# Stick-breaking heads in pairs, with the mask added by a matmul and the breaks in two fp32r passes

## The chip, the cores and the metric

The kernel runs on one core of one Trainium2 chip. The metric is the device time of one execution in microseconds (us), median over runs. Engines: TensorE (PE), VectorE (DVE), ScalarE (ACT), GpSimd (POOL) and the queue engine SyncE (SP).

## The reference, cut to what matters

Two blocks of layers over 256 tokens of width 1024. The first block is an HGRN2 layer and a forgetting-attention layer. The second is a sparse-attention layer with a feed-forward, then the layer of this change, stick-breaking attention with 16 heads of 64, and another feed-forward. The time of all of it counts; the change is in stick-breaking attention:

```python
def stick_breaking_attention(q, k, v):
    def block(args):
        strict = key_pos[None, :] < q_pos[:, None]
        z = jnp.einsum('bthd,bshd->bhts', qb, k).astype(jnp.float32) * (HEAD_DIM_2 ** -0.5)
        brk = jnp.where(strict, jax.nn.softplus(z), 0.0)
        later = jnp.pad(brk[..., 1:], ((0, 0), (0, 0), (0, 0), (0, 1)))
        remain = lax.cumsum(later, axis=3, reverse=True)
        log_a = jax.nn.log_sigmoid(z) - remain
        a = jnp.where(strict, jnp.exp(log_a), 0.0).astype(v.dtype)
        o = jnp.einsum('bhts,bshd->bthd', a, v)
```

Its inputs q, k, v are `h @ w_qkv`, its output goes through `w_out` and is added to x.

## The kernel before, in words

**Dense work.** Weights come in pieces of 1 MB on SP's queue into three slots (L1242). Each piece is two halves. ACT rounds a half to fp32r into `w_hi` (L1271), DVE writes the remainder as fp32r into `w_lo` (L1592), and PE multiplies activations, split the same way, in three fp32r products (L646, L647, L650 for features; L709, L710, L714 for output halves, 12 matmuls of 512 columns). There are four slots of halves, so ACT and DVE run up to four halves ahead; `advance(upto)` makes them, and `unit_of` calls it before it waits for a PSUM unit. PSUM banks 0 to 3 are dense units, 4 to 7 belong to the attention stages.

**The attention stage.** Keys lie on partitions and queries on the free axis. A head's scores are 384 columns: key block 0 by 256 queries, key block 1 by the later 128. A head takes these steps:

1. `z_scores` (PE, L1176, L1178): two fp32 matmuls with 64 rows, on array rows 0-63 for even heads and 64-127 for odd ones.
2. Abs, Exp, Ln on ACT (L1561 to L1563), and max(z, 0) plus that on DVE (L2029): softplus, the breaks.
3. POOL sets the two diagonal blocks' masked entries to zero with an affine select (L566).
4. `minus_breaks` (PE, L1185 to L1187): three fp32 matmuls with constant triangles add the negative sum of later breaks to z in the same bank.
5. Exp on ACT (L1555); another affine select on POOL (L560).
6. `weighted_values` (PE, L1200, L1201): two fp32 matmuls, 64 columns wide, into bank 7, partitions 0-63 or 64-127 by the head's parity.
7. After each odd head DVE copies bank 7 to `o_full` (L2036), and POOL splits it in high and low part (`split_output`, L508 and L511) for the output matmul.

Scores rotate over banks 4, 5 and 6. PE's loop over i (L1205) does the breaks of head i-2, the values of head i-3, the scores of head i, and then one dense half: for i below 12 a half of the remaining q and k projections, after that a half of the output projection, which waits for POOL's split. ACT, DVE and POOL have loops of their own in a written order; nothing plans them. ACT fetches queries (`take_queries`), DVE keys (`take_keys`, L2014) when a projection unit is full.

**Other places of note.** The index scores of the sparse attention (L1057) are fp32 matmuls with 64 rows, four heads in a row, alternating between the two row halves. The value projection there (L1070 to L1072) has fp32r matmuls of 128 columns. At the end of the stage `add_y` on DVE adds the result to x, after it has made the next low parts. At the start, SP loads c and the identity and ones (L1235, L1236), then the weights; PE turns c with the identity, ACT takes silu, and DVE sums the modulation weights with it (L1672). The other constants come on POOL's queue (L502).

Of the kernel before, what the change touches and what calls it, by code (L numbers as in the profile page):

```python
# [124 lines left out]
def build(nc, a, const, mask, out):  # L125
# [7 lines left out]
    with ExitStack() as ctx:  # L133
# [16 lines left out]
        f_pick = sb("f_pick", [48, HA], F32R)  # L150
        big = sb("big", [P, 5, ARRAY])
# [3 lines left out]
        cst = sb("cst", [P, const.shape[1]])  # L155
        att_mask = sb("att_mask", [P, 2, P], I32)
        cols = sb("cols", [P, 256])
        small = sb("small", [P, 256])
        work = sb("work", [P, 3584])

        ident, ones, ones64 = cst[:, 0:128], cst[:, 128:256], cst[:, 256:384]
        neg_after, neg_ones = cst[:, 384:512], cst[:, 512:640]
        causal = cst[:, 640:1024]
        chunk_go = cst[:, 1024:1280]
        inv_count = cst[:, 1280:1344].rearrange("p (g t) -> p g t", g=4)
# [180 lines left out]
        for name in ("sig_ready ln_ready scan_ready exp_ready spread_ready spread_exp kin_ready "  # L346
# [8 lines left out]
                     "up_silu g_full g_hi sb_z sb_ln sb_soft sb_masked sb_log sb_exp sb_sel sb_o sb_out"  # L355
# [104 lines left out]
        def sb_ln_t(i):  # L460
            return work[:, (i % 2) * S3:(i % 2) * S3 + S3]

        def sb_brk(i):
            return work[:, (2 + i % 3) * S3:(2 + i % 3) * S3 + S3]

        def sb_prob(i):
            return work[:, (5 + i % 3) * S3:(5 + i % 3) * S3 + S3]
# [23 lines left out]
        def _(pool):  # L491
            pool.memset(vec_rows[1], 0.0).then_inc(pool_chain, 1)
# [9 lines left out]
            pool.dma_start(cst[:, 256:], const[:, 256:]).then_inc(masks_in, 16)  # L502
# [73 lines left out]
        def _(pe):  # L576
# [590 lines left out]
            def z_scores(h):  # L1167

                if h % 4 == 0:
                    wait_read(pe, f"od_q{h // 4}", 0)  # L1170
                    wait_read(pe, f"od_k{h // 4}", 0)
                if h >= 3:
                    pe.wait_ge(st("sb_exp"), h - 2)
                rows = slice(HD2 * (h % 2), HD2 * (h % 2) + HD2)
                bank = ps[:, 4 + h % 3, :]
                pe.matmul(bank[:, 0:T], odk[rows, h // 2, 0:P], odq[rows, h // 2, :], start=True, stop=False,  # L1176
                          skip_group_check=True)
                pe.matmul(bank[:, T:S3], odk[rows, h // 2, P:T], odq[rows, h // 2, P:T], start=False, stop=False,  # L1178
                          skip_group_check=True).then_inc(st("sb_z"), 1)

            def minus_breaks(h):

                pe.wait_ge(st("sb_masked"), h + 1)
                bank, b = ps[:, 4 + h % 3, :], sb_brk(h)
                pe.matmul(bank[:, 0:T], neg_after, b[:, 0:T], start=False, stop=False, skip_group_check=True)  # L1185
                pe.matmul(bank[:, P:T], neg_ones, b[:, T:S3], start=False, stop=False, skip_group_check=True)
                pe.matmul(bank[:, T:S3], neg_after, b[:, T:S3], start=False, stop=True, skip_group_check=True)\  # L1187
                    .then_inc(st("sb_log"), 1)

            def weighted_values(h):  # L1190
                pe.wait_ge(st("sb_sel"), h + 1)
                if h == 0:
                    wait_read(pe, "od_v", 3)
                    wait_read(pe, "od_v", 2)
                if h % 2 == 0 and h >= 2:
                    pe.wait_ge(st("sb_out"), h // 2)
                rows = slice(HD2 * (h % 2), HD2 * (h % 2) + HD2)
                bank, pr = ps[rows, 7, :], sb_prob(h)
                vh = lambda s: odv[:, s, h * HD2:(h + 1) * HD2]
                pe.matmul(bank[:, 0:T], vh(0), pr[:, 0:T], start=True, stop=False)  # L1200
                pe.matmul(bank[:, P:T], vh(1), pr[:, T:S3], start=False, stop=True).then_inc(st("sb_o"), 1)  # L1201

            pe.wait_ge(x_done, 16)
            bank = None
            for i in range(HO + 3):  # L1205
                if 2 <= i < HO + 2:
                    minus_breaks(i - 2)
                if i >= 3:
                    weighted_values(i - 3)
                if i < HO:  # L1210
                    z_scores(i)
                if i < 12:
                    if i % 2 == 0:
                        bank = open_unit(f"od_{'qk'[i // 2 % 2]}{1 + i // 4}")
                        s = next_half("od_in")
                        used(s, features(bank[:, 0:T], s, SELF))
                    else:
                        s = next_half("od_in")
                        close_unit(features(bank[:, T:2 * T], s, SELF), s)
                        used(s)  # L1220
                else:
# [33 lines left out]
        def _(act):  # L1255
            def link(ins):
                then("act", act, ins)
# [291 lines left out]
            for i in range(HO + 2):  # L1549
                if i >= 2:  # L1550
                    h = i - 2
                    act.wait_ge(st("sb_log"), h + 1)
                    if h >= 3:
                        act.wait_ge(st("sb_o"), h - 2)
                    act.activation(sb_prob(h), ps[:, 4 + h % 3, 0:S3], ACT.Exp).then_inc(st("sb_exp"), 1)  # L1555
# [530 lines left out]
```

## Time and profile before

| what | us |
|---|---|
| median of 3 runs | 1337.49 (1335.97 to 1373.87) |
| the profiled execution | 1334.04 |
| its span in the profile | 1332.3 |
| TensorE busy | 1245.0 |
| VectorE busy | 785.6 |
| ScalarE busy | 613.4 |
| GpSimd busy | 107.6 |

The span is the time from the first to the last instruction of the profiled execution; the execution has 1.7 us around it. Busy times of engines overlap, so they don't add up to the span. A matmul's record is from its start to its last result, longer than the distance between the starts of two matmuls in a stream.

### The profile page before, as it was taken

To read this page: it belongs to the slowest core of one execution; us is meant where nothing else is said; L and a number is where in the kernel's file an instruction comes from. 1 tells how busy PE (TensorE), PEld (TensorE's weight loads), DVE (VectorE), ACT (ScalarE), POOL (GpSimd) and SP (SyncE) were. 2 spreads that over 40 slices of the span, in tenths; PEclk is the share of its full clock that TensorE was granted. 3 is DMA by queue.
4 is the path that set the end of the run, shared out by engine and by line. 5 is a ranking of instruction groups with operands and counts; after the bars stand their busy time and mean duration, and the time that the engine had idled before them with its cause. 6 is when DMAs were issued, how large, how long until landed. Compare 5 with 4: busy or idle time off the path is not lost.

```text
span 1332.3 us, 21042 instructions
## 1 busy us (share of the span) xinstructions
PE 1245.0 (93%) x8609; PEld 1139.1 (85%) x8609; DVE 785.6 (59%) x1245; ACT 613.4 (46%) x950; POOL 107.6 (8%) x172
## 2 busy tenths in 40 slices
PE   2899999998989899999998699999999999899998
PEld 2889989876789899887888479999989887899997
DVE  7888987654595354555546756555554433655554
ACT  2557623433455354554444335434453654544442
POOL 0200000031030000112100410000000133000000
PEclk9999999999999999999989589999999999999999
DMA  9896779402557465322522054555545322555552
GB/s 328 293 307 190 253 249 313 165 1 85 184 175 215 124 213 165 124 91 69 170 92 72 32 177 141 190 189 189 190 158 171 114 96 76 176 173 183 186 189 95
DMA packets 164880, 219.94 MB, mean 165 GB/s; under 512 B 5868, under 2 KB 135696, under 8 KB 164784
## 3 DMA queue, kind: packets, MB, share of 16 engines
q1 hardware_dynamic: 163984, 216.82, 50.3%
q0 software_dynamic: 800, 1.77, 0.4%
q8 instruction: 69, 1.13, 0.4%
q14 instruction: 27, 0.22, 0.0%
HBM read 217.53 MB, written 1.05 MB: 164 GB/s over the span
## 4 chain that ended last, share of the span: by engine, by line
PE 74%; DVE 12%; DMA 6%; ACT 6%; issue 2%; SPq 0%; ACTq 0%; DVEq 0%
PE ps L646 12%; PE ps L650 11%; PE ps L647 11%; PE ps L709 5%; PE ps L714 5%; PE ps L710 5%; DMA raw_weights<-in_a_w_in 4%; DVE w_lo L1592 4%; PE ps L687 3%; PE ps L682 3%; PE ps L683 3%; DVE acc L1674 2%; ACT w_hi L1271 1%; PE ps L962 1%; PE ps L907 1%
## 5 line engine op out<-in xcount | busy, mean ns | idle before, releaser
L1592 DVE TENSOR_TENSOR w_lo<-raw_weights,w_hi 128x1024 fp32r<-128x1024 f32 x348 | 423.7, 1228 | 282.3 <-ACT w_hi L1271 280.7
L1271 ACT ACTIVATE w_hi<-raw_weights 128x1024 fp32r<-128x1024 f32 x348 | 362.8, 1054 | 415.5 <-PE ps L714 110.6
L646 PE MATMUL ps<-act_hi,w_hi 128*128 128x256 f32 x1616 | 405.6, 289 | 3.8 <-ACT w_hi L1271 3.8
L647 PE MATMUL ps<-act_lo,w_hi 128*128 128x256 f32 x1616 | 397.4, 283 | 0.0
L646 PEld LDWEIGHTS ps<-act_hi,w_hi 128*128 128x128 f32 x1616 | 310.4, 192 | 12.1 <-issue 8.5
L647 PEld LDWEIGHTS ps<-act_lo,w_hi 128*128 128x128 f32 x1616 | 310.7, 192 | 3.3 <-issue 2.4
L650 PE MATMUL ps<-act_hi,w_lo 128*128 128x256 f32 x1616 | 228.0, 284 | 7.1 <-DVE w_lo L1592 7.1
L650 PEld LDWEIGHTS ps<-act_hi,w_lo 128*128 128x128 f32 x1616 | 209.2, 193 | 8.0 <-DVE w_lo L1592 7.9
L709 PE MATMUL ps<-w_hi,act_hi 128*128 128x512 f32 x320 | 126.7, 396 | 2.5 <-DVE work L1777 1.9
L710 PE MATMUL ps<-w_hi,act_lo 128*128 128x512 f32 x320 | 125.4, 392 | 0.0
L714 PE MATMUL ps<-w_lo,act_hi 128*128 128x512 f32 x320 | 86.9, 392 | 0.0
L1674 DVE SCALAR_TENSOR_TENSOR acc<-raw_weights,small,acc 128x512 f32<-128x512 f32 x112 | 84.1, 751 | 4.1 <-DMA raw_weights<-in_mod_w 0.5
L682 PE MATMUL ps<-w_hi,act_hi 128*128 128x256 f32 x320 | 81.0, 289 | 5.0 <-DVE big L1822 3.4
L683 PE MATMUL ps<-w_hi,act_lo 128*128 128x256 f32 x320 | 80.6, 288 | 0.0
L709 PEld LDWEIGHTS ps<-w_hi,act_hi 128*128 128x128 f32 x320 | 60.4, 189 | 16.1 <-DVE work L1777 2.3
L714 PEld LDWEIGHTS ps<-w_lo,act_hi 128*128 128x128 f32 x320 | 60.6, 190 | 12.8
L710 PEld LDWEIGHTS ps<-w_hi,act_lo 128*128 128x128 f32 x320 | 60.5, 189 | 11.8
L508 POOL CAST act_hi<-work 128x256 fp32r<-128x256 f32 x44 | 26.6, 604 | 519.2 <-DVE work L1782 255.9
L682 PEld LDWEIGHTS ps<-w_hi,act_hi 128*128 128x128 f32 x320 | 62.9, 197 | 6.1 <-DVE big L1822 4.2
L683 PEld LDWEIGHTS ps<-w_hi,act_lo 128*128 128x128 f32 x320 | 63.0, 197 | 0.2 <-issue 0.2
L1531 ACT ACTIVATE work<-ps 128x256 f32<-128x256 f32 x44 | 16.9, 385 | 68.3 <-PE ps L650 68.2
L687 PE MATMUL ps<-w_lo,act_hi 128*128 128x256 f32 x320 | 45.8, 287 | 0.3 <-DVE w_lo L1592 0.3
(258 smaller groups left out, 1421.4 us busy)
## 6 DMA issues: line engine op xcount, KB each, us to landing
raw_weights<-in_ffn_w SPq DMA_DIRECT2D x66, 1024.0 KB, 5.2
raw_weights<-in_a_w_in SPq DMA_DIRECT2D x32, 1024.0 KB, 6.1
raw_weights<-in_mod_w SPq DMA_DIRECT2D x24, 1024.0 KB, 5.9
raw_weights<-in_kv_w SPq DMA_DIRECT2D x16, 1024.0 KB, 5.6
raw_weights<-in_b_w_in SPq DMA_DIRECT2D x16, 1024.0 KB, 5.4
raw_weights<-in_od_w_qkv SPq DMA_DIRECT2D x12, 1024.0 KB, 5.2
raw_weights<-in_kv_mod_w SPq DMA_DIRECT2D x8, 1024.0 KB, 5.8
raw_weights<-in_a_w_out SPq DMA_DIRECT2D x8, 1024.0 KB, 5.0
```

The costliest lines, as they stand in the source:

```text
L646: pe.matmul(dst, wh[:, k, :], act_hi[:, base + k, :], start=(k == 0), stop=False)
L647: pe.matmul(dst, wh[:, k, :], act_lo[:, base + k, :], start=False, stop=False)
L650: ins = pe.matmul(dst, wl[:, k, :], act_hi[:, base + k, :], start=False, stop=(k == KD - 1))
L682: pe.matmul(dst, act_hi[:, base + k, tok], wh[:, k, :], start=(k == 0), stop=False)
L683: pe.matmul(dst, act_lo[:, base + k, tok], wh[:, k, :], start=False, stop=False)
L687: ins = pe.matmul(dst, act_hi[:, base + k, tok], wl[:, k, :], start=False, stop=(k == KD - 1))
L709: pe.matmul(dst, act_hi[:, chunk, tok], wh[:, cols_], start=first, stop=False)
L710: pe.matmul(dst, act_lo[:, chunk, tok], wh[:, cols_], start=False, stop=False)
L714: ins = pe.matmul(dst, act_hi[:, chunk, tok], wl[:, cols_], start=False, stop=last)
L1271: act.activation(half_view(w_hi, s), HALVES[s][2], ACT.Copy).then_inc(hi_done, 1)
L1592: dve.tensor_tensor(half_view(w_lo, s), HALVES[s][2], half_view(w_hi, s).bitcast(F32), ALU.subtract).then_inc(lo_done, 1)
L1674: ins = dve.scalar_tensor_tensor(out=acc[:, m % 2, :], in0=w[:, k, :], scalar=c, in1=acc[:, m % 2, :], op0=ALU.mult, op1=ALU.add)
```

## The change

The heads go in pairs of one even and one odd head, each with its own score bank (4 and 5, or 6 and 7). The mask is no affine select any more: ahead of the scores, an fp32r matmul of the identity with a triangle of -1e30 writes both diagonal blocks. The breaks are written twice by DVE, in fp32 and rounded to fp32r, POOL subtracts the two for a low part, and PE adds them in two fp32r passes. The values of a pair go back into the pair's score banks, and DVE copies them in two halves. PE's order per pair is: values of the pair before last, a dense half, breaks of the last pair, scores of this pair, a dense half. The constant matrices are loaded as fp32r, all on POOL's queue.

```diff
+        cst_r = sb("cst_matrices", [P, 5 * P], F32R)
+        cst = sb("cst_rows", [P, const.shape[1] - 5 * P])
...
+        sb_ln_t, sb_brk = ([work[:, (n + e) * S3:(n + e + 1) * S3] for e in range(2)] for n in (0, 2))
+        sb_brk_hi, sb_brk_lo = ([work_r[:, (n + e) * S3:(n + e + 1) * S3] for e in range(2)] for n in (4, 2))
+        sb_prob = [work[:, (6 + e) * S3:(7 + e) * S3] for e in range(2)]
+        far_r = big_r[:, 2 * ARRAY:2 * ARRAY + P]
+
+        def diagonal_blocks(v):
+            return v.rearrange("p (b t) -> p b t", b=3)[:, 0:3:2, :]
+
+        def sb_bank(h):
+            return ps[:, 4 + h % 4, :]
...
+            pool.dma_start(cst_r[:, 0:256], const[:, 0:256].bitcast(F32R)).then_inc(ident_in, 16)
...
-            pool.dma_start(cst[:, 256:], const[:, 256:]).then_inc(masks_in, 16)
+            pool.dma_start(cst_r[:, 256:], const[:, 256:640].bitcast(F32R)).then_inc(masks_in, 16)
+            pool.dma_start(cst[:, :], const[:, 640:]).then_inc(masks_in, 16)
...
-            for i in range(HO + 3):
-                if 2 <= i < HO + 2:
-                    pool.wait_ge(st("sb_exp"), i - 1)
-                    part = sb_prob(i - 2).rearrange("p (b t) -> p b t", b=3)[:, 0:3:2, :]
-                    pool.affine_select(out=part, in_=part, compare_op=ALU.is_gt, fill=0.0, base=0,
-                                       pattern=[[0, 2], [1, P]], channel_multiplier=-1).then_inc(st("sb_sel"), 1)
-                if i < HO:
-
-                    pool.wait_ge(st("sb_soft"), i + 1)
-                    part = sb_brk(i).rearrange("p (b t) -> p b t", b=3)[:, 0:3:2, :]
-                    pool.affine_select(out=part, in_=part, compare_op=ALU.is_gt, fill=0.0, base=0,
-                                       pattern=[[0, 2], [1, P]], channel_multiplier=-1).then_inc(st("sb_masked"), 1)
-                if i >= 4 and i % 2 == 0:
-                    c = (i - 4) // 2
+            pool.wait_ge(st("ds_split"), HE // 2)
+            pool.tensor_scalar(far_r, causal[:, 0:P], -1.0, FAR, ALU.is_ge, ALU.mult).then_inc(st("sb_far"), 1)
+            for p in range(HO // 2 + 2):
+                if p < HO // 2:
+                    for h in (2 * p, 2 * p + 1):
+                        pool.wait_ge(st("sb_soft"), h + 1)
+                        pool.tensor_tensor(sb_brk_lo[h % 2], sb_brk[h % 2], sb_brk_hi[h % 2].bitcast(F32), ALU.subtract)\
+                            .then_inc(st("sb_lo"), 1)
+                if 1 <= p <= HO // 2:
+                    c = p - 1
                     split_output(c, o_full[:, c % 2, :], st("sb_out"), st("sb_split"), OUT2 + c)
...
+            def z_scores(p):
+                if p % 2 == 0:
+                    wait_read(pe, f"od_q{p // 2}", 0)
+                    wait_read(pe, f"od_k{p // 2}", 0)
+                if p >= 2:
+                    pe.wait_ge(st("sb_out"), p - 1)
+                pair = [(sb_bank(h), slice(HD2 * (h % 2), HD2 * (h % 2) + HD2)) for h in (2 * p, 2 * p + 1)]
+                for bank, _ in pair:
+                    pe.matmul(diagonal_blocks(bank[:, 0:S3]), ident_r,
+                              far_r.rearrange("p (b t) -> p b t", b=1).to_broadcast([P, 2, P]),
+                              start=True, stop=False, skip_group_check=True)
+                for bank, rows in pair:
+                    pe.matmul(bank[:, 0:T], odk[rows, p, 0:P], odq[rows, p, :], start=False, stop=False,
+                              skip_group_check=True)
+                for bank, rows in pair:
+                    ins = pe.matmul(bank[:, T:S3], odk[rows, p, P:T], odq[rows, p, P:T], start=False, stop=False,
+                                    skip_group_check=True)
+                ins.then_inc(st("sb_z"), 1)
+            def minus_breaks(p):
+                for h in (2 * p, 2 * p + 1):
+                    bank = sb_bank(h)
+                    pe.wait_ge(st("sb_lo"), h + 1)
+                    for b in (sb_brk_hi[h % 2], sb_brk_lo[h % 2]):
+                        pe.matmul(bank[:, 0:T], neg_after_r, b[:, 0:T], start=False, stop=False, skip_group_check=True)
+                        pe.matmul(bank[:, P:T], neg_ones_r, b[:, T:S3], start=False, stop=False, skip_group_check=True)
+                        ins = pe.matmul(bank[:, T:S3], neg_after_r, b[:, T:S3], start=False,
+                                        stop=(b is sb_brk_lo[h % 2]), skip_group_check=True)
+                    ins.then_inc(st("sb_log"), 1)
+            def weighted_values(p):
+                pe.wait_ge(st("sb_exp"), 2 * p + 2)
+                if p == 0:
                     wait_read(pe, "od_v", 3)
                     wait_read(pe, "od_v", 2)
+                heads = [(h, sb_bank(h)[HD2 * (h % 2):HD2 * (h % 2) + HD2, :], sb_prob[h % 2])
+                         for h in (2 * p, 2 * p + 1)]
+                for h, bank, pr in heads:
+                    pe.matmul(bank[:, 0:T], odv[:, 0, h * HD2:(h + 1) * HD2], pr[:, 0:T], start=True, stop=False)
+                for h, bank, pr in heads:
+                    ins = pe.matmul(bank[:, P:T], odv[:, 1, h * HD2:(h + 1) * HD2], pr[:, T:S3], start=False, stop=True)
+                ins.then_inc(st("sb_o"), 1)
+            def dense_half(i):
                 if i < 12:
+                    s = next_half("od_in")
                     if i % 2 == 0:
+                        od_bank[0] = open_unit(f"od_{'qk'[i // 2 % 2]}{1 + i // 4}")
+                        used(s, features(od_bank[0][:, 0:T], s, SELF))
                     else:
+                        close_unit(features(od_bank[0][:, T:2 * T], s, SELF), s)
                         used(s)
+                elif i < 19:
                     if i == 12:
                         pe.wait_ge(unit_free["a"], before("a", unit[0] - 1))
                         pe.wait_ge(unit_free["v"], before("v", unit[0] - 1))
                     pe.wait_ge(st("sb_split"), i - 11)
                     out_half("od_out", OUT2 + i - 12, i == 12, False)
+            pe.wait_ge(x_done, 16)
+            pe.wait_ge(st("sb_far"), 1)
+            od_bank = [None]
+            for p in range(HO // 2 + 2):
+                if p >= 2:
+                    weighted_values(p - 2)
+                dense_half(2 * p)
+                if 1 <= p <= HO // 2:
+                    minus_breaks(p - 1)
+                if p < HO // 2:
+                    z_scores(p)
+                dense_half(2 * p + 1)
             pe.wait_ge(st("sb_split"), 8)
             out_half("od_out", OUT2 + 7, False, True)
             norm(5)
...
-            sp.dma_start(cst[:, 0:256], const[:, 0:256]).then_inc(ident_in, 16)
...
+            last_v = unit_half[FIRST["od_v"] + 3]
+            for p in range(HO // 2 + 1):
+                if p % 2 == 1 and p < 6:
+                    take_queries(1 + p // 2)
+                advance(last_v + NSPLIT + 2 * p - 1)
+                if p >= 1:
+                    for h in (2 * p - 2, 2 * p - 1):
+                        act.wait_ge(st("sb_log"), h + 1)
+                        if p >= 2:
+                            act.wait_ge(st("sb_o"), p - 1)
+                        act.activation(sb_prob[h % 2], sb_bank(h)[:, 0:S3], ACT.Exp).then_inc(st("sb_exp"), 1)
+                if p < HO // 2:
+                    act.wait_ge(st("sb_z"), p + 1)
+                    for h in (2 * p, 2 * p + 1):
+                        e = h % 2
+                        if p >= 1:
+                            act.wait_ge(st("sb_soft"), h - 1)
+                        link(act.activation(sb_ln_t[e], sb_bank(h)[:, 0:S3], ACT.Abs))
+                        link(act.activation(sb_ln_t[e], sb_ln_t[e], ACT.Exp, scale=-1.0))
+                        act.activation(sb_ln_t[e], sb_ln_t[e], ACT.Ln, bias=1.0).then_inc(st("sb_ln"), 1)
+                    advance(last_v + NSPLIT + 2 * p)
...
-            dve.wait_ge(masks_in, 32)
+            dve.wait_ge(masks_in, 48)
...
+            last_v = unit_half[FIRST["od_v"] + 3]
+            for p in range(HO // 2 + 2):
+                if p % 2 == 0 and 0 < p <= 6:
+                    take_keys(p // 2)
+                if p >= 2:
+                    c = p - 2
+                    dve.wait_ge(st("sb_o"), c + 1)
+                    if c >= 2:
+                        dve.wait_ge(st("sb_split"), c - 1)
+                    dve.tensor_copy(o_full[0:HD2, c % 2, :], sb_bank(2 * c)[0:HD2, 0:T])
+                    dve.tensor_copy(o_full[HD2:P, c % 2, :], sb_bank(2 * c + 1)[HD2:P, 0:T]).then_inc(st("sb_out"), 1)
+                if p < HO // 2:
+                    advance(last_v + NSPLIT + 2 * p - 1)
+                    for h in (2 * p, 2 * p + 1):
+                        e = h % 2
+                        dve.wait_ge(st("sb_ln"), h + 1)
+                        if p >= 1:
+                            dve.wait_ge(st("sb_log"), h - 1)
+                        dve.scalar_tensor_tensor(out=sb_brk[e], in0=sb_bank(h)[:, 0:S3], scalar=0.0, in1=sb_ln_t[e],
+                                                 op0=ALU.max, op1=ALU.add)
+                        dve.scalar_tensor_tensor(out=sb_brk_hi[e], in0=sb_bank(h)[:, 0:S3], scalar=0.0, in1=sb_ln_t[e],
+                                                 op0=ALU.max, op1=ALU.add).then_inc(st("sb_soft"), 1)
+                    advance(last_v + NSPLIT + 2 * p)
```

## Rows read from the trace of the kernel before

**Rows 1.** The page's table of engines: busy time, share of the span, instructions.

```profile
PE 1245.0 (93%) x8609; PEld 1139.1 (85%) x8609; DVE 785.6 (59%) x1245; ACT 613.4 (46%) x950; POOL 107.6 (8%) x172
```

**Rows 2.** Windows, the changed stretch: length, each engine's busy time, granted clock, DMA share, GB/s.

```profile
1031.90:1126.70 94.80, 94.80 (x586) 80.50 (x585) 33.33 (x43) 53.12 (x88) 26.67 (x46) 1.00 0.30 99
```

**Rows 3.** Waits of 1028 to 1135 us: waiter, releaser, total, times, longest.

```profile
PEld ps L1176 <- ACT work L1555: 1.7, 10, 0.2
```

**Rows 4.** Timeline, PE: one head (start, duration, engine, line, shapes, xcount).

```profile
1050.03 0.59 PE L1185 MATMUL ps<-work,cst 128*128 128x256 f32 x2
...
1051.00 0.65 PE L1200 MATMUL ps<-work,big 128*64 128x256 f32 x2
...
1051.79 0.70 PE L1176 MATMUL ps<-big 64*128 64x256 f32 x2
...
1052.64 0.39 PE L646 MATMUL ps<-act_hi,w_hi 128*128 128x256 f32 x1
...
1052.86 0.28 PE L647 MATMUL ps<-act_lo,w_hi 128*128 128x256 f32 x1
...
1055.62 0.59 PE L1185 MATMUL ps<-work,cst 128*128 128x256 f32 x2
```

**Rows 5.** Timeline, PE: fp32r matmuls of 128 columns.

```profile
699.03 0.27 PE L1072 MATMUL ps<-w_lo,act_hi 128*128 128x128 f32 x1
699.14 0.27 PE L1070 MATMUL ps<-w_hi,act_hi 128*128 128x128 f32 x1
```

**Rows 6.** Index scores L1057 on PE: one window of it, then the timeline.

```profile
694.14:694.17 0.03, 0.03 (x2) 0.03 (x2) 0.50 0.00 0
...
694.14 1.80 PE L1057 MATMUL ps<-big 64*128 64x128 f32 x16
695.87 0.39 PE L646 MATMUL ps<-act_hi,w_hi 128*128 128x256 f32 x1
```

**Rows 7.** Timeline, ACT, DVE and POOL beside [rows 4].

```profile
1050.88 0.68 DVE L2014 COPY big<-ps 128x512 f32<-128x512 f32 x1
...
1052.74 0.49 ACT L1561 ACTIVATE work<-ps 128x384 f32<-128x384 f32 x1 [1.15 <-PE ps L1178]
...
1054.38 0.56 DVE L2029 SCALAR_TENSOR_TENSOR work<-ps,work 128x384 f32<-128x384 f32 x1 [2.81 <-ACT work L1563]
...
1055.33 1.23 DVE L1592 TENSOR_TENSOR w_lo<-raw_weights,w_hi 128x1024 fp32r<-128x1024 f32 x1
1055.36 1.45 POOL L508 CAST act_hi<-work 128x256 fp32r<-128x256 f32 x1
```

**Rows 8.** Timeline, an output half of the stretch and its tail.

```profile
1118.33 0.50 PE L709 MATMUL ps<-w_hi,act_hi 128*128 128x512 f32 x1
...
1118.92 0.40 POOL L508 CAST act_hi<-work 128x256 fp32r<-128x256 f32 x1 [0.32 <-DVE work L2036]
...
1119.40 0.74 POOL L511 TENSOR_TENSOR act_lo<-work,act_hi 128x256 fp32r<-128x256 f32 x1
...
1121.18 0.59 PE L1185 MATMUL ps<-work,cst 128*128 128x256 f32 x2
...
1126.78 0.42 DVE L2036 COPY work<-ps 128x256 f32<-128x256 f32 x1 [7.93 <-PE ps L1201]
...
1127.12 5.35 DVE L1592 TENSOR_TENSOR w_lo<-raw_weights,w_hi 128x1024 fp32r<-128x1024 f32 x4
...
1128.68 1.57 POOL L511 TENSOR_TENSOR act_lo<-work,act_hi 128x256 fp32r<-128x256 f32 x1
...
1130.31 0.50 PE L709 MATMUL ps<-w_hi,act_hi 128*128 128x512 f32 x1 [0.58 <-POOL act_lo L511]
```

**Rows 9.** Timeline, the start, then a DMA issue: xcount, KB, us to landing.

```profile
1.23 0.35 SPq L1236 DMA_DIRECT2D cst<-shape_constants  x1
...
6.98 0.49 DVE L1672 TENSOR_SCALAR acc<-raw_weights,small 128x512 f32<-128x512 f32 x1 [6.06 <-DMA raw_weights<-in_mod_w]
...
work<-in_ev_k_norm_g POOLq DMA_DIRECT2D x2, 0.2 KB, 5.8
```

More of the change, by code:

```diff
@@ L150, in build @@
         f_pick = sb("f_pick", [48, HA], F32R)
+        with nc.sbuf_tensor("big_rounded", [P, 5 * ARRAY], F32R) as big_r:
+            pass
         big = sb("big", [P, 5, ARRAY])
@@ L158, in build @@
         small = sb("small", [P, 256])
+        with nc.sbuf_tensor("work_rounded", [P, 3584], F32R) as work_r:
+            pass
         work = sb("work", [P, 3584])
[L161 to L165, printed above, removed]
+        ident_r, ones_r, ones64_r, neg_after_r, neg_ones_r = (cst_r[:, n * P:(n + 1) * P] for n in range(5))
+        ident, ones = ident_r.bitcast(F32), ones_r.bitcast(F32)
+        ones64, neg_after, neg_ones = ones64_r.bitcast(F32), neg_after_r.bitcast(F32), neg_ones_r.bitcast(F32)
+        causal = cst[:, 0:384]
+        chunk_go = cst[:, 384:640]
+        inv_count = cst[:, 640:704].rearrange("p (g t) -> p g t", g=4)
         def grid(n, heads=HA):
@@ L1165, in _ @@
                 project_tokens("od_v", "od_in", SELF)
[L1167 to L1188, printed above, removed]
@@ L1190, in weighted_values @@
-            def weighted_values(h):
-                pe.wait_ge(st("sb_sel"), h + 1)
-                if h == 0:
+            def z_scores(p):
[16 more added lines that the diff above has]
+                ins.then_inc(st("sb_z"), 1)
@@ L1193, in weighted_values @@
+            def weighted_values(p):
+                pe.wait_ge(st("sb_exp"), 2 * p + 2)
+                if p == 0:
                     wait_read(pe, "od_v", 3)
                     wait_read(pe, "od_v", 2)
[L1195 to L1211, printed above, removed]
+                heads = [(h, sb_bank(h)[HD2 * (h % 2):HD2 * (h % 2) + HD2, :], sb_prob[h % 2])
+                         for h in (2 * p, 2 * p + 1)]
@@ L1220, in _ @@
                         used(s)
-                else:
+                elif i < 19:
                     if i == 12:
@@ L1548, in _ @@
                     .then_inc(unit_free["a"], 1)
[L1549 to L1555, printed above, removed]
-                if i < HO:
-                    act.wait_ge(st("sb_z"), i + 1)
-                    if i >= 2:
-                        act.wait_ge(st("sb_soft"), i - 1)
-                    link(act.activation(sb_ln_t(i), ps[:, 4 + i % 3, 0:S3], ACT.Abs))
-                    link(act.activation(sb_ln_t(i), sb_ln_t(i), ACT.Exp, scale=-1.0))
-                    act.activation(sb_ln_t(i), sb_ln_t(i), ACT.Ln, bias=1.0).then_inc(st("sb_ln"), 1)
-                    advance(unit_half[FIRST["od_v"] + 3] + i + NSPLIT)
-                if i < 12 and i % 4 == 2:
-                    take_queries(1 + i // 4)
+            last_v = unit_half[FIRST["od_v"] + 3]
[19 more added lines that the diff above has]
+                    advance(last_v + NSPLIT + 2 * p)
             advance(first_half[AT[("w1", 1, 0)]] + 1)
@@ L2020, in _ @@
                 dve.tensor_copy(odv[:, 1, (u // 2) * HALF:(u // 2 + 1) * HALF], bank).then_inc(unit_free["v"], 1)
-            for i in range(HO + 3):
-                if i < HO:
-                    advance(unit_half[FIRST["od_v"] + 3] + i + NSPLIT - 1)
-                    if i < 13 and i % 4 == 0 and i > 0:
-                        take_keys(i // 4)
-                    dve.wait_ge(st("sb_ln"), i + 1)
-                    if i >= 3:
-                        dve.wait_ge(st("sb_log"), i - 2)
-                    dve.scalar_tensor_tensor(out=sb_brk(i), in0=ps[:, 4 + i % 3, 0:S3], scalar=0.0, in1=sb_ln_t(i),
-                                             op0=ALU.max, op1=ALU.add).then_inc(st("sb_soft"), 1)
-                if i >= 4 and i % 2 == 0:
-                    h = i - 3
-                    dve.wait_ge(st("sb_o"), h + 1)
-                    if h >= 4:
-                        dve.wait_ge(st("sb_split"), h // 2 - 1)
-                    dve.tensor_copy(o_full[:, (h // 2) % 2, :], ps[:, 7, 0:T]).then_inc(st("sb_out"), 1)
+            last_v = unit_half[FIRST["od_v"] + 3]
```

14 lines of the change are left out of this document (1 added, 13 removed).

## The prediction

> **What bounds the kernel now.** First I read the table of engines and the 40 slices: TensorE (PE) is busy for 93% of the span [rows 1]. Then I cut out the stretch that the change touches, from the first z matmul at 1031.90 us to the next-to-last output half at 1126.70: 94.8 us, all of it covered by PE, at granted clock 1.00 (2.4 GHz), with DVE busy 33 us, ScalarE (ACT) 53, GpSimd (POOL) 27 and the DMA engines at 0.30 [rows 2]. So the stretch is bound by what PE streams, and a change is worth what it takes off PE's stream, unless it makes PE wait. The view of waits agrees: the others wait for PE and for each other, and the longest entry in which PE waits is 1.7 us in total [rows 3].
>
> A full profiled execution is 1334.04 us (span 1332.3, 1.7 around it); the median of the runs shown is 1337.49, 3.45 higher. The sum below is a difference, so I apply it to both: to 1334.04 for the profile, to 1337.49 for the predicted time. About 2% (27 us) is what a measurement of this kernel tells from no change; the whole stretch is 95 us, of which dense work is more than half, so most outcomes lie within it.
>
> **One head before, on PE** [rows 4]. minus_breaks takes 1050.03 to 1051.00 = 0.97 us, weighted_values to 1051.79 = 0.79, z_scores to 1052.64 = 0.85. An fp32 matmul appears as two passes, each 0.21 for 256 columns and 0.11 for 128, so one head's 384 columns stream in 0.64. The rest is the change of tile shape (128x128 to 128x64 to 64x128 and back): 0.85 less 0.64 leaves 0.21, some 0.10 ahead of the new shape's first pass and some 0.11 in it. The first dense matmul after a change is also slow (0.22 to the next instead of 0.12): 0.10 more. Over the stretch: 16 x (0.97+0.79+0.85) + 19 x 0.10 = 43.7. Check: 94.8 less 12 dense halves of 2.88 (24 x 0.12) and 6 output halves of 2.75 (1118.33 to 1121.18 less 0.10, [rows 8]) is 43.7 too.
>
> **The breaks in fp32r.** Each head goes from three fp32 matmuls (six passes) to six fp32r ones: high and low part, 256+128+128 columns each. Is an fp32r matmul of 128 columns slow? The token projection at 699 us has exactly these (128x128 weights, 128 columns): starts 0.11 apart [rows 5]; 256 columns have 0.12 [rows 4]. So 2 x (0.12+0.11+0.11) = 0.68 a head, 10.9 in all.
>
> **The mask.** A new fp32r matmul of 256 columns per head (identity against -1e30, read with step zero, written in two blocks): no row has that pattern. Below it can't beat 0.11, above I take an fp32 matmul of 256 columns, 0.43. I take 0.12, since the columns and type are the dense ones: 1.9 for 16, range 1.8 to 6.9. Then comes the change to 64x128: 8 x 0.10 = 0.8. In exchange POOL loses 32 affine selects.
>
> **z in pairs.** Now the matmuls of two heads stand side by side on array rows 0-63 and 64-127, into different banks. Do they run together? At 694 us the index scores do the same for four heads with no wait between: 16 passes from 694.14 to the next dense start at 695.87 = 1.73 us, where four heads in series need 4 x 0.64 = 2.6 and the change; the first 0.03 us already holds two of them, begun together, at clock 0.50 (1.2 GHz) [rows 6]. So heads in opposite row halves overlap. A pair at best costs what one head did, 0.85; in series 0.85+0.64 = 1.49. Perfect twos would take 1.3 and the change, 1.5, somewhat less than the 1.73 (part of it at the lower clock), so I take 0.85+0.12 = 0.97: 7.8 for eight pairs (6.8 to 11.9).
>
> **Values in pairs.** The weights are 128x64, and the two heads write PSUM rows 0-63 and 64-127. No row of before shows two column tiles next to each other with different data. Bounds: 0.79+0.10 (it now follows a dense half, so a change of shape stands ahead of it) = 0.89 and 0.89+0.64 = 1.53; I take 1.01, by the nearest row, the z-like one: 8.1 (7.1 to 12.2). The Trainium skill (TensorE: Matmul & The Clock Gate, "Measured speedup vs the span model") gives three packed column tiles 2.38 times the speed; by it a pair would take somewhat over half of its series, which is an estimate from that page and no run here shows it.
>
> **Changes of shape.** Per pair 6 become 4. Those into z and values are counted above; the slow first dense matmul comes 16 times instead of 19: 1.6.
>
> Sum after: 10.9+1.9+0.8+7.8+8.1+1.6 = 31.1 against 43.7: 12.6 us less. A pair's period falls from 11.17 (two of 1055.62-1050.03 = 5.59) to about 9.6.
>
> **Does anything else become late?** I lay a steady pair on a clock S that starts where PE has streamed z of pair p, with durations of [rows 7]. ACT: Abs at S+0.2, three steps 1.6 per head, so the second head's Ln ends at S+3.3; then one or two high parts of weights. DVE: the breaks are now computed twice (fp32 and rounded), 2 x 0.56 per head; the first head is done at S+2.9, the second at S+4.4. That is 8.9 us more DVE work over the stretch, hidden while DVE has room (33 us of 95). POOL's subtraction for the low part: 256 columns take 0.73 alone, so 384 about 1.07 (estimate): head one S+4.0, head two S+5.5. But at S+4.3 DVE starts a weight low part, and beside such an instruction POOL's cast took 1.45 instead of 0.40 [rows 7, 8]: it ran on only when DVE's was over. So head two is ready at S+6.6. PE wants it after dense (3.1), values (1.0), dense (3.1) and the first head's breaks (0.7): S+7.9. That is 1.3 of cover; without it each us late costs 8 us in all. The Trainium skill (GPSIMD Engine Reference, the table row on SBUF interfaces) says that POOL contends with DVE instructions in a 2-port mode or with two SBUF inputs; by it the breaks and the output copies, which read PSUM, leave POOL alone, and the sum stays.
> The second wait: z of the pair after needs the outputs copied and, in pairs 2, 4 and 6, new keys. DVE then does low part (to S+5.5), another low part that the key unit asks for (S+6.8), keys 0.68 (S+7.4), two copies of 0.41 (S+8.1). PE asks at S+8.6. Cover 0.5; if gone, it costs that excess three times. Exp: both heads are done 1 us after the breaks, PE asks 4 us after. At the ends: in the output halves (2.85) the first cover falls to about 0.9. Weights: ACT makes the halves two ahead as before.
> Tail: now the chain goes values, copy (0.41), four weight low parts on DVE, residual add, and PE waits 0.6 us for POOL's last split [rows 8]. The copy becomes two: 0.4 us later.
> Start: the identity moves from SP's queue to POOL's, which delays it (a small one of POOL's took 5.8 to land). Two short steps of PE and ACT stand between it and DVE's first sum, which starts at 6.98 when its weights land, so it may land up to about 6. SP's weight DMAs go out 0.4 earlier [rows 9], of which I count 0.3 as gain (0 to 0.4; if the identity lands later than 6, a loss of the excess). The masks' DMA becomes two, one issue more on POOL, long ahead of the scans that use it.
>
> Total: -12.6 + 0.4 - 0.3 = -12.5: the profiled execution 1321.5, the median 1325.0.
>
> **Rivals.**
> 1. Column tiles don't overlap, row tiles do: +0.52 x 8 = +4.2, 1329.2. For it: no row shows column tiles together. Against: rows do for the other direction.
> 2. Neither overlaps, for instance because two-pass fp32 matmuls in alternation block each other: +8.3, 1333.3, so that the pairs do little of what they seem to. Against: [rows 6] had fp32 in two passes too.
> 3. The other side: POOL's low part is late and PE stands before the second head's breaks. The gain of 1.6 a pair is used up when it ends at S+9.5. If POOL gets no turn before DVE's whole run ends (S+8.1) and its subtraction is then stretched like the cast (1.07+1.2), it ends at S+10.4: 2.5 x 8 = 20 lost, less 12.5: 1345. For it: the stretched cast, and 1.57 us for a subtraction in the tail. Against: that tail subtraction got in between four back-to-back DVE instructions [rows 8], so POOL waits for one, not for the run.
>
> **Chances.** Forecast 0.70, rival 1 0.17, rival 2 0.07, rival 3 0.06. The range: down to perfect overlap of both (-2 us) and the early start, and some us for run to run, 1319; up to rival 2's 1333. Faster by over 2% would need 27 us, more than perfect overlap gives (14.5): 0.02 for something unseen. Slower by over 2% needs rival 3 at nearly twice its price: 0.03. Within: 0.95.
>
> **What would show it.** In the profile after: breaks 0.68 a head, no 0.2 gaps for their 128-column matmuls; the mask's two matmuls 0.12 each; z and values of a pair starting in twos and 0.9 to 1.0 each; a period of 9.6; no PE idle in the stretch; POOL's second low part stretched to about 2; tail wait 1.0 instead of 0.6. Wrong would be: values near 1.5 (rival 1), PE waiting for POOL ahead of the breaks (rival 3) or for DVE's output copy ahead of the mask, a mask matmul of 0.2 or more (+1.3 or more).

## The result, and the profile after

The change makes the kernel faster by a little: the median is 1333.22 us against 1337.09, and the ratio of the kernel after to the kernel before is 0.9957 with a 95% interval of 0.9937 to 0.9978, so 3 to 8 us less, well under 2%. The forecast was 12.5 us less (median 1325.0); 1333.22 lies just above the upper end of its range, 1333. Some executions of either kernel take some 20 us or more longer, the first profiled one after the change among them (1360.09 us, granted clock 0.50 from 250 to 300 us, far ahead of the stage), so the ratio is taken over the others alone, and the rows below are from a second profile of the same kernel, 1330.98 us for the execution, span 1329.1.

To leave the rest of the program out, I measure the stage from the first matmul of the norm ahead of it to the first of the norm behind it. Before, these stand at 992.53 and 1136.04 us, a distance of 143.5:

```profile
992.53 0.68 PE L773 MATMUL ps<-big,x 128*128 128x128 f32 x4 [0.55 <-DVE big L1605]
...
1136.04 4.15 PE L773 MATMUL ps<-big,x 128*128 128x128 f32 x32 [2.71 <-DVE big L1605]
```

After:

```profile
994.14 4.15 PE L779 MATMUL ps<-big,x 128*128 128x128 f32 x32 [0.55 <-DVE big L1626]
```

```profile
1126.00 0.50 PE L715 MATMUL ps<-w_hi,act_hi 128*128 128x512 f32 x1 [0.70 <-POOL act_lo L521]
...
1131.86 5.32 PE L779 MATMUL ps<-big,x 128*128 128x128 f32 x31 [2.84 <-DVE big L1626]
```

(Timeline of PE: start, duration, engine, line, operation, names, shapes, xcount, and in brackets the idle time ahead and its releaser.) That is 137.7, so the stage takes 5.8 us less. The part of the kernel ahead of the stage takes 1.6 us more (994.14 against 992.53). The kernels below are all the same there, and their profiles lie anywhere between 991.5 and 997.4, so nothing shows this to be an effect of the change. The part behind takes 1.0 us more (span less the second norm's start: 197.2 against 196.3), and this one belongs to the change. All of it lies in the norm itself (window; length, PE's busy time, granted clock, DMA share, GB/s; before, then after):

```profile
1136.04:1140.20 4.16, 4.07 (x32) 1.00 0.30 95
...
1131.86:1137.20 5.34, 5.34 (x32) 0.68 0.19 60
```

From the norm's first matmul to the next dense one it is 6.46 us, at a lower clock, and 5.48 before. PE stood for 2.84 us ahead of the norm, and for 2.71 before the change. The part behind is 197.2 to 197.6 us in all four profiles with this tail (both of the changed kernel, e_keys3, e_late_keys), and 196.2 to 196.3 in the five kernels below whose stop there is only 1.7 us. So the whole gain in the profiles is 5.8 less 1.0 = 4.8 us.

Now one pair, where [rows 4] had one head (timeline of PE, the pair from 1062.87 on):

```profile
1062.87 0.28 PE L1199 MATMUL ps<-work_rounded,cst_matrices 128*128 128x256 f32 x1
...
1064.19 0.45 PE L1182 MATMUL ps<-big_rounded,cst_matrices 128*128 128x256 f32 x2
1064.56 0.70 PE L1186 MATMUL ps<-big 64*128 64x256 f32 x4
1065.10 0.39 PE L1189 MATMUL ps<-big 64*128 64x128 f32 x4
1065.42 0.39 PE L652 MATMUL ps<-act_hi,w_hi 128*128 128x256 f32 x1
...
1068.48 0.65 PE L1213 MATMUL ps<-work,big 128*64 128x256 f32 x4
1068.97 0.39 PE L1215 MATMUL ps<-work,big 128*64 128x128 f32 x4
1069.28 0.39 PE L652 MATMUL ps<-act_hi,w_hi 128*128 128x256 f32 x1
...
1072.25 0.28 PE L1199 MATMUL ps<-work_rounded,cst_matrices 128*128 128x256 f32 x1
```

Breaks of both heads take 1062.87 to 1064.19 = 1.32, 0.66 a head (0.97 before). The two mask matmuls and the change of shape take 0.37. The scores of the pair, x4 in one entry that is hardly longer than the x2 of one head, take 1064.56 to 1065.42 = 0.86; the values 1068.48 to 1069.28 = 0.80. One head had 0.85 and 0.79 [rows 4]. So two heads now cost what one did, and the period is 9.38 against 2 x 5.59 = 11.18.

But not all pairs are like this. The windows of two pairs, of a standstill and of the output half behind it (length; busy time of PE, weight loads, DVE, ACT and POOL; granted clock; DMA share; GB/s):

```profile
1052.70:1062.87 10.17, 9.59 (x80) 8.73 (x79) 6.49 (x12) 6.33 (x11) 4.61 (x5) 1.00 0.36 108
1062.87:1072.25 9.38, 9.38 (x80) 8.63 (x79) 5.23 (x7) 5.86 (x10) 4.57 (x4) 1.00 0.36 116
1088.80:1092.99 4.19, 0.07 (x3) 0.03 (x1) 4.19 (x5) 1.24 (x2) 1.92 (x1) 0.86 0.32 84
1092.99:1098.24 5.25, 5.25 (x12) 4.10 (x13) 0.65 (x2) 0.00 (x0) 1.14 (x2) 0.50 0.32 133
```

The pair of 1052.7 has PE busy for 9.59 of 10.17 us. The third window, 4.19 us, holds the last 0.07 us of the values; then PE stands still for 4.12 us, in which DVE is busy all the time. The output half behind it runs at granted clock 0.50 (1.2 GHz) throughout and takes 5.25 us; the next but one, at full clock, takes 2.90 (1104.71 to 1107.61). Who waits (waiter, releaser, us, times, longest):

```profile
PE ps L715 <- issue: 4.1, 1, 4.1
...
PE ps L1182 <- DVE work L2052: 1.2, 2, 0.6
```

What DVE does meanwhile is what answers to [rows 7]:

```profile
1087.78 1.01 POOL L572 TENSOR_TENSOR work_rounded<-work,work_rounded 128x384 fp32r<-128x384 f32 x1 [3.70 <-DVE work_rounded L2062]
...
1088.00 0.65 PE L1213 MATMUL ps<-work,big 128*64 128x256 f32 x4
...
1088.18 0.56 DVE L2060 SCALAR_TENSOR_TENSOR work<-ps,work 128x384 f32<-128x384 f32 x1 [0.47 <-ACT work L1586]
...
1088.48 0.39 PE L1215 MATMUL ps<-work,big 128*64 128x128 f32 x4
1088.65 0.55 DVE L2062 SCALAR_TENSOR_TENSOR work_rounded<-ps,work 128x384 fp32r<-128x384 f32 x1
1089.13 3.16 DVE L1613 TENSOR_TENSOR w_lo<-raw_weights,w_hi 128x1024 fp32r<-128x1024 f32 x2
1089.28 1.92 POOL L572 TENSOR_TENSOR work_rounded<-work,work_rounded 128x384 fp32r<-128x384 f32 x1 [0.49 <-DVE work_rounded L2062]
...
1092.21 0.68 DVE L2035 COPY big<-ps 128x512 f32<-128x512 f32 x1
1092.81 0.40 DVE L2051 COPY work<-ps 64x256 f32<-64x256 f32 x1
...
1092.99 0.77 PE L715 MATMUL ps<-w_hi,act_hi 128*128 128x512 f32 x1 [4.12 <-issue]
```

L715 at 1092.99 is the first half of the output projection. It follows the values (L1213, L1215) at once and waits for the last keys: the output accumulates in banks 0 to 3, and one of them still holds the last key unit until DVE has copied it (L2035 at 1092.21). DVE comes to that copy only after the breaks of both heads (to 1089.2) and two weight low parts (L1613 x2, 3.16 us). PE could have begun at 1088.9. The line says "issue" because no record shows this release; I read it from the copy's end at about 1092.9 and the start at 1092.99, and e_keys3 and e_late_keys below test it.

### The profile page after: what moved, and what is told of

It is laid out like the page before. It is cut to its first block, busy times and chain, and to the rows that moved or that the text cites. A ratio compares the mean times of both kernels' runs of the same rounds, so it can differ in the third digit from the quotient of the medians.

```text
span 1358.3 us, 21072 instructions
## 1 busy us (share of the span) xinstructions
PE 1265.8 (93%) x8625; PEld 1157.6 (85%) x8625; DVE 800.1 (59%) x1269; ACT 612.8 (45%) x950; POOL 117.3 (9%) x159
## 4 chain that ended last, share of the span: by engine, by line
PE 73%; DVE 12%; DMA 7%; ACT 5%; issue 2%; SPq 0%; ACTq 0%; DVEq 0%
PE ps L652 11%; PE ps L656 10%; PE ps L653 10%; PE ps L715 5%; PE ps L716 5%; PE ps L720 5%; DMA raw_weights<-in_a_w_in 5%; DVE w_lo L1613 4%; PE ps L693 3%; PE ps L689 3%; PE ps L688 3%; DVE acc L1695 2%; PE ps L859 2%; ACT w_hi L1289 1%; PE ps L870 1%
## 5 line engine op out<-in xcount | busy, mean ns | idle before, releaser
L1613 DVE TENSOR_TENSOR w_lo<-raw_weights,w_hi 128x1024 fp32r<-128x1024 f32 x348 | 426.8, 1239 | 278.2 <-ACT w_hi L1289 276.8
L652 PEld LDWEIGHTS ps<-act_hi,w_hi 128*128 128x128 f32 x1616 | 310.3, 192 | 15.7 <-issue 12.6
L715 PE MATMUL ps<-w_hi,act_hi 128*128 128x512 f32 x320 | 128.2, 401 | 6.6 <-issue 4.1
L715 PEld LDWEIGHTS ps<-w_hi,act_hi 128*128 128x128 f32 x320 | 61.2, 191 | 20.8 <-issue 4.8
L518 POOL CAST act_hi<-work 128x256 fp32r<-128x256 f32 x44 | 23.6, 535 | 557.8 <-DVE work L1803 287.1
L572 POOL TENSOR_TENSOR work_rounded<-work,work_rounded 128x384 fp32r<-128x384 f32 x16 | 23.6, 1475 | 296.1 <-DVE work_rounded L2062 296.1
```

Source lines behind the costliest of these rows:

```text
L652: pe.matmul(dst, wh[:, k, :], act_hi[:, base + k, :], start=(k == 0), stop=False)
L715: pe.matmul(dst, act_hi[:, chunk, tok], wh[:, cols_], start=first, stop=False)
L1613: dve.tensor_tensor(half_view(w_lo, s), HALVES[s][2], half_view(w_hi, s).bitcast(F32), ALU.subtract).then_inc(lo_done, 1)
```

## The experiments

All are compared with the kernel before on the same chip; e_fp32, e_z_apart, e_in_turn and e_best ran on another chip than the first four. All are within 2% of the kernel before. "Stage" is the distance between the two norms as above (143.5 before, 137.7 after the change).

| run | ratio to before (95%) | stage, us |
|---|---|---|
| after_again | 0.9970 (0.9948 to 0.9992) | 137.7 |
| e_keys3 | 0.9924 (0.9901 to 0.9946) | 132.0 |
| e_late_keys | 0.9980 (0.9960 to 1.0001) | 138.3 |
| e_order | 0.9891 (0.9871 to 0.9912) | 129.4 |
| e_fp32 | 0.9908 (0.9874 to 0.9942) | 132.1 |
| e_z_apart | 0.9951 (0.9922 to 0.9979) | 136.2 |
| e_in_turn | 0.9889 (0.9845 to 0.9934) | 129.5 |
| e_best | 0.9890 (0.9847 to 0.9933) | 128.4 |

**after_again.** No edit.

> The changed kernel again, unaltered, for a profile beside the next ones. My theory: pairs save some 14 us of TensorE's stream in the attention stage, and 6.5 of them are lost at one place, the first output half of pair 6: it waits for the last key unit, which DVE copies only after two weight low parts (4.1 us of standing, then some 2.4 us at the lower clock), and 1.5 at the scores of pairs 2 and 4. Theory expects ratio 0.996 to the kernel before, and the standing of about 4 us again. Rival A (TensorE's clock is lower all over, because more runs at once) expects granted clock below 1.00 in many stretches of the stage. Rival B (the start, identity 3.4 us later) expects the first features matmul later by a microsecond or more.

The standstill of 4.1 us is there again and so is the gain. In the stage, granted clock is 1.00 in the two pairs above and falls only with the standstill, which speaks against rival A. For rival B, the start:

```profile
1.23 0.78 POOL L500 DMA_DIRECT2D cst_matrices<-shape_constants  x1 [0.80 <-POOLq L2100]
...
7.20 0.24 PE L802 MATMUL ps<-cst_matrices,work 8*128 8x8 f32 x1 [7.20 <-DMA cst_matrices<-shape_constants]
...
7.68 0.49 DVE L1693 TENSOR_SCALAR acc<-raw_weights,small 128x512 f32<-128x512 f32 x1 [6.83 <-ACT small L1335]
```

The identity is used at 7.20 where it was at 3.46, and DVE's first sum starts at 7.68, not 6.98 [rows 9]. Yet the first norm's matmuls start at 29.3 us in this profile and at 29.2 in that of before, and the first features matmul, which rival B wanted a microsecond or more later, at 38.61 and before at 39.32. So the late identity costs nothing that these profiles show. Whether the earlier weight DMAs give back what it costs was not tested alone.

**e_keys3.** The last key unit is copied ahead of the low parts.

```diff
-            def take_keys(u):
-                bank = unit_of(f"od_k{u}", 0)
+            def take_keys(u, ahead=True):
+                n = FIRST[f"od_k{u}"]
+                if ahead:
+                    advance(unit_half[n] + NSPLIT - 1)
+                dve.wait_ge(unit_ready, n + 1)
+                bank = unit_bank(n)
...
-                if p % 2 == 0 and 0 < p <= 6:
+                if p % 2 == 0 and 0 < p < 6:
                     take_keys(p // 2)
...
+                    if p == 5:
+                        take_keys(3, False)
                     advance(last_v + NSPLIT + 2 * p)
```

> The last key unit is copied right after the breaks of pair 5, ahead of any low part; nothing else is moved. Theory: the 4.1 us of standing and the 2.4 us of lower clock behind it go, ratio 0.991 (5 to 7 us less than the changed kernel). Rival A and rival B: the wait was hidden or made up elsewhere, ratio stays 0.995 to 0.997.

```profile
1089.95 0.39 PE L1215 MATMUL ps<-work,big 128*64 128x128 f32 x4
1091.37 0.47 PE L715 MATMUL ps<-w_hi,act_hi 128*128 128x512 f32 x1 [1.03 <-issue]
...
1094.18 0.28 PE L1199 MATMUL ps<-work_rounded,cst_matrices 128*128 128x256 f32 x1
```

The stop shrinks from 4.1 to 1.03 us, the output half is at full clock (1091.37 to 1094.18 = 2.81 instead of 5.25), and the stage loses 5.7 us: 3.1 of standing and 2.4 of clock are 5.5. One copy in another place is worth as much as the whole change had brought. Rivals A and B, by which moving the copy would have changed nothing, are out.

**e_late_keys.** One DVE instruction on unused data stands ahead of that copy.

```diff
+                if p == 6:
+                    dve.tensor_tensor(big[:, 3, 0:1024], big[:, 2, 1024:2048], big[:, 2, 2048:3072], ALU.subtract)
                 if p % 2 == 0 and 0 < p <= 6:
                     take_keys(p // 2)
```

> One more DVE instruction of 1.2 us (a subtraction of unused data, 1024 columns) stands ahead of the last key unit's copy. Theory: the first output half comes 1.2 us later and the lower clock behind it lasts as long or longer, so 1 to 2.5 us more than the changed kernel, ratio 0.997 to 0.998. Rival A and B: nothing changes, since the wait is not what costs.

```profile
1096.13 0.76 PE L715 MATMUL ps<-w_hi,act_hi 128*128 128x512 f32 x1 [5.26 <-issue]
...
1100.98 0.28 PE L1199 MATMUL ps<-work_rounded,cst_matrices 128*128 128x256 f32 x1
```

The stop grows from 4.12 to 5.26 us, by 1.14 where I expected 1.2. (The instruction itself took 2.02 us, as POOL's subtraction now runs beside it, but the second low part behind it is then back to 1.2.) The half behind the stop takes 4.85 (1096.13 to 1100.98) instead of 5.25, since the clock came back inside it, so the stage is 0.6 us longer and not 1 to 2.5: the wait does what I said, the clock's part doesn't grow with it. By time alone the run can't be told from the changed kernel.

**e_order.** New keys, output copies, both low parts, breaks. `take_keys` is that of e_keys3.

```diff
                 if p % 2 == 0 and 0 < p <= 6:
-                    take_keys(p // 2)
+                    take_keys(p // 2, False)
...
+                if p <= HO // 2:
+                    advance(last_v + NSPLIT + 2 * p - 1)
                 if p < HO // 2:
-                    advance(last_v + NSPLIT + 2 * p - 1)
                     for h in (2 * p, 2 * p + 1):
...
-                    advance(last_v + NSPLIT + 2 * p)
```

> DVE's order in every pair: new keys, output copies, then both weight low parts, then breaks. Theory: besides the 6.5 us of the last key unit, the two waits of 0.74 us of the scores for the output copies go, and POOL's low part of the second head no longer runs beside a weight low part (1.0 us instead of 1.9). Ratio 0.990, period of a pair 9.4 us in all pairs. Rival: if these waits are of no weight, ratio as e_keys3; if late low parts now hold TensorE or the weight DMAs, it is slower than e_keys3.

```profile
PE ps L715 <- POOL act_lo L521: 1.2, 1, 1.2
PE ps L715 <- issue: 1.0, 1, 1.0
```

```profile
1081.04 0.55 DVE L2067 SCALAR_TENSOR_TENSOR work_rounded<-ps,work 128x384 fp32r<-128x384 f32 x1
...
1081.50 0.41 DVE L2055 COPY work<-ps 64x256 f32<-64x256 f32 x1
...
1081.66 1.02 POOL L572 TENSOR_TENSOR work_rounded<-work,work_rounded 128x384 fp32r<-128x384 f32 x1 [0.49 <-DVE work_rounded L2067]
...
1081.92 0.43 DVE L2056 COPY work<-ps 64x256 f32<-64x256 f32 x1
...
1082.38 2.72 DVE L1613 TENSOR_TENSOR w_lo<-raw_weights,w_hi 128x1024 fp32r<-128x1024 f32 x2
```

The waits of the mask matmuls for the output copies are gone, and POOL's second subtraction takes 1.02 instead of 1.92, as it now runs beside copies that read PSUM (L2055, L2056). The stage is 2.6 us shorter than in e_keys3; the two waits were 1.5 of it. PE's idle time before the second norm also fell from 2.83 to 1.66, because one of the four low parts of the tail is made earlier, while the wait for POOL's last split grew from 0.72 to 1.17. The norm behind the stage is at granted clock 1.00 again, which is another 1.0 us outside the stage. One part of the expectation missed: the first output half still waits 1.0 us for the last keys.

**e_fp32.** The breaks of e_order in fp32 again, without the rounded copy and the subtraction.

```diff
-                    for b in (sb_brk_hi[h % 2], sb_brk_lo[h % 2]):
-                        pe.matmul(bank[:, 0:T], neg_after_r, b[:, 0:T], start=False, stop=False, skip_group_check=True)
...
+                    b = sb_brk[h % 2]
+                    pe.matmul(bank[:, 0:T], neg_after, b[:, 0:T], start=False, stop=False, skip_group_check=True)
...
```

> Built on e_order (keys, outputs, low parts, breaks; ratio 0.989). The breaks go back to one fp32 array and three fp32 matmuls per head; the rounded copy on DVE and the subtraction on POOL are gone. Theory (the stretch is bound by TensorE's stream once the waits are gone): a head's breaks take 0.86 instead of 0.68 us, so 16 x 0.18 = 2.8 us more than e_order, ratio 0.991. Rival (DVE and POOL are what sets the time): it gets faster, since DVE loses 8.9 us of work, ratio below 0.989.

The stage is 2.7 us longer, near the 2.8 expected, but it is made up of two parts. A pair's period is 9.77 us (1060.24 to 1070.01) where e_order has 9.38 (1074.77 to 1084.15), so the fp32 passes cost 0.39 a pair and 3.1 in all. At the first output half the stop is 0.57 us instead of 1.03, since DVE comes to the last keys sooner. So DVE's 8.9 us of extra work and POOL's subtractions are covered but for 0.46 us at that one place. The ratios 0.9908 and 0.9891 have overlapping intervals, so this is read from the profile.

**e_z_apart.** The second head's breaks stand between the two heads' scores.

```diff
-                if 1 <= p <= HO // 2:
+                if 1 <= p < HO // 2:
+                    minus_breaks(p - 1, (0,))
+                    z_scores(p, (0,))
+                    minus_breaks(p - 1, (1,))
+                    z_scores(p, (1,))
...
```

> Built on e_order. In pairs 1 to 7 the second head's breaks of the pair before stand between the scores of the first and of the second head, so that the two heads' scores can't run together. Theory (scores of a pair run together): 0.64 of stream and two more changes of tile shape (some 0.4) per pair, 7 x 1.05 = 7.4 us more than e_order, ratio 0.9946. Rival (they don't gain from standing together): the changes of shape alone, 3 us, ratio 0.9913.

```profile
1084.17 0.70 PE L1193 MATMUL ps<-big 64*128 64x256 f32 x2
1084.71 0.38 PE L1196 MATMUL ps<-big 64*128 64x128 f32 x2
1085.02 0.38 PE L1207 MATMUL ps<-work_rounded,cst_matrices 128*128 128x256 f32 x1
...
1085.85 0.70 PE L1176 MATMUL ps<-big 64*128 64x256 f32 x2
1086.38 0.38 PE L1178 MATMUL ps<-big 64*128 64x128 f32 x2
```

Scores are in twos again (x2), each head 0.85, and the stage is 6.8 us longer, near 7.4 and far from 3. With some 0.4 of it for the changes of shape, running together is worth about 0.6 a pair.

**e_in_turn.** Within a pair, head after head.

```diff
                 for bank, rows in pair:
                     pe.matmul(bank[:, 0:T], odk[rows, p, 0:P], odq[rows, p, :], start=False, stop=False,
                               skip_group_check=True)
-                for bank, rows in pair:
                     ins = pe.matmul(bank[:, T:S3], odk[rows, p, P:T], odq[rows, p, P:T], start=False, stop=False,
                                     skip_group_check=True)
```

(and the same in the values)

> Built on e_order. Scores and values of a pair are written head after head (256 and 128 columns of the one, then of the other) instead of alternating. Theory (TensorE runs matmuls of different tiles together also when two of one tile come first, as the index scores at 694 us did): within 1 us per hundred of e_order, at most 0.2 us per pair more, ratio 0.989 to 0.990. Rival (the order of issue holds the second tile back until the first head's last pass): 0.43 less overlap at each of 16 places, 7 us more, ratio 0.994.

```profile
1082.79 0.71 PE L1186 MATMUL ps<-big 64*128 64x256 f32 x4
1083.33 0.40 PE L1188 MATMUL ps<-big 64*128 64x128 f32 x4
...
1086.72 0.66 PE L1212 MATMUL ps<-work,big 128*64 128x256 f32 x4
1087.20 0.40 PE L1213 MATMUL ps<-work,big 128*64 128x128 f32 x4
```

Both heads are again in one entry (x4), and the stage is 129.5 against 129.4: no cost. The alternation that the change writes out is not needed.

**e_best.** e_order with new keys copied between the breaks of the two heads.

```diff
-                if p % 2 == 0 and 0 < p <= 6:
-                    take_keys(p // 2)
...
                         e = h % 2
+                        if e == 1 and p % 2 == 1 and p < 6:
+                            take_keys(1 + p // 2, False)
                         dve.wait_ge(st("sb_ln"), h + 1)
```

> Built on e_order. DVE copies new keys between the breaks of the two heads of the odd pair before, instead of after both. Theory: the 1.0 us that the first output half still waits for the last keys goes, nothing else changes: 1 us less than e_order, ratio 0.988, hardly to be told from it by time alone; the profile shows the wait gone. Rival: the second head's breaks come 0.7 us later and hold up TensorE, 0.5 to 2 us more.

```profile
1085.04 0.39 PE L1215 MATMUL ps<-work,big 128*64 128x128 f32 x4
1085.46 0.47 PE L715 MATMUL ps<-w_hi,act_hi 128*128 128x512 f32 x1
...
1088.28 0.28 PE L1199 MATMUL ps<-work_rounded,cst_matrices 128*128 128x256 f32 x1
```

The output half follows the values directly and the stage is 128.4, 1.0 less than e_order. It is 15.1 us less than before and 9.3 less than the changed kernel; by time (0.9890) it is the equal of e_order and e_in_turn.

## Why the prediction was wrong, point by point

**Bound, and the price of each part: right.** The stretch was bound by PE's stream, and PE's stream became shorter as said, by a little more. Breaks 0.68 a head: 0.66. Mask 0.12 each: 0.37 for two and the change of shape, where the sum had 0.34. Scores and values of a pair 0.97 and 0.91 without the change of shape ahead: 0.86 and 0.80, perfect overlap, the lower bound. Rivals 1 and 2 are out. The median of 1333.22 is nearly the 1333.3 of rival 2, but by chance: its cause, heads that don't overlap, did not occur. By these numbers the stream saves 14.5 us rather than 12.6. The Trainium skill (TensorE: Matmul & The Clock Gate, "Measured speedup vs the span model") gives three packed column tiles 2.38 times the speed, from which I had estimated somewhat over half of the series for two. The trace agrees: 0.80 is 0.56 of the 0.79 + 0.64 that two heads take in series.

**The step that failed is "Does anything else become late?".** I followed the copy of the last key unit to one thing that waits for it, the scores of the next pair, and gave it until S+8.6. The first that waits is the first output half, which needs the bank and stands right behind the values, at about S+4.1. It had this wait before the change too (L1223, L1224). My own clock had DVE done with the keys at S+7.4, so the text held the numbers for 3.3 us of standing and didn't put them together. It was 4.1, and the half behind it ran at the lower clock for 2.4 more: 6.5 together. e_keys3 took 5.7 us away by moving this one copy. Before the change the same wait cost nothing: DVE began to copy the last keys at 1095.58 us and took 0.68, and the first output half began at 1097.33, behind breaks, values and scores.

**The second cover, 0.5 us, was mis-sized.** The scores of pairs 2 and 4 waited for the output copies, 0.74 us each as the distance between the last breaks and the mask shows (0.86 instead of 0.11). The prediction had named such a wait among the signs of being wrong. I had counted 1.23 us for a weight low part; beside POOL's subtraction two of them took 3.16, which is 0.70 more. The slowing goes both ways, and [rows 8] had it: four took 5.35 us beside POOL's split.

**POOL's low part: right.** It took 1.92 us beside a weight low part and 1.01 beside the breaks, which read PSUM, and PE never waited for it before the breaks. The Trainium skill (GPSIMD Engine Reference, the table row on SBUF interfaces) names contention of POOL with DVE instructions in a 2-port mode or with two SBUF inputs. The weight low part has two SBUF inputs and the breaks have one, so the trace agrees with it in both cases. Rival 3, the slower one, did not occur, but it is the kin of what did: DVE's run of low parts was the cause, with keys and not breaks as the thing that came late.

**Ends.** The tail cost 0.7 us in the stage and not 0.4 (from the last values to the second norm 10.86 us, 10.16 before). Behind the stage it cost 1.0 us more that I had put at nothing, the norm at the lower clock. The start gave nothing that the profiles show, instead of 0.3.

The sum again, in the stage: 14.5 saved, less 6.5, 1.5 and 0.7, is 5.8, as measured. Less the 1.0 in the norm behind, 4.8 are left, within the 3 to 8 us that the runs show.

## What to carry to other kernels

When a part of the stream gets shorter, list every wait of the bounding engine in program order, the old ones too, and give each its own time of asking: a copy with two users has to be early for the first. An engine that makes things ahead should do them after the copies that someone waits for. A stop of the bounding engine can cost more than its length, in what runs behind it, so look also past the end of the stretch that was changed. Two heads with 64 rows or 64 columns each cost here what one does on TensorE, and the order in which their matmuls were written didn't matter; other work between the two heads' scores did.

## What was not expected of the hardware

A stop of 4.1 us of TensorE was followed by 5.25 us at granted clock 0.50, so it cost 6.5 us in all. Stops of 1.03 us (e_keys3) and of 0.74 us in the same stage were followed by full clock. The stop of 2.84 us ahead of the second norm was followed by 5.34 us at 0.68, the 2.71 us of before by full clock, and so were those of 1.66 to 1.72 us in e_order and the kernels built on it. Two column tiles with fp32 weights and different moving data ran fully together (0.80 us for a pair, 0.79 for one head), for which no row of before spoke.
